# Paired LayerNorm chunks and one transfer for each pair of expert weight slices, in a hybrid encoder layer on eight cores

## The chip, the cores and the metric

The kernel runs on one Trainium2 chip, on 8 cores at once, one batch element to a core. Each core works alone: there is no exchange between them. The metric is the device time of the slowest core in microseconds. Two runs of the kernel before gave 4778.8 and 4773.87 us, with a median of 4776.34 us.

## The reference

One encoder layer with width 1024, for a sequence of 2048 tokens per core, in float32. In order:

```python
h = layer_norm(x, emb_ln_g, emb_ln_b)
u = h @ w_in                         # split for the two head groups
hg_out = hgrn2_group(...)            # gated linear recurrence, forward and backward
da_out = diff_attention_group(...)   # differential attention, 4 heads
mix = concat(hg_out, da_out) @ w_mix_out
h = layer_norm(ALPHA * h + mix, ...)
h = layer_norm(ALPHA * h + memory_cross_attention(h, mem, ...), ...)
# expert-choice MoE: each of 16 experts takes the 256 tokens with the largest affinity
a = silu(xs @ w_gate[e]) * (xs @ w_up[e])       # xs: 256 x 1024, w_gate, w_up: 1024 x 2048
y = (a @ w_down[e]) * gates                      # w_down: 2048 x 1024, scattered back to the tokens
h = layer_norm(ALPHA * h + moe(h), ln3_g, ln3_b)
```

A `layer_norm` subtracts the row's mean, divides by the root of its variance plus 1e-5, multiplies by g and adds b. The change touches the first LayerNorm (over x), the last one (whose result is the output), and the way in which w_gate and w_up reach the chip.

## The kernel before, in words

The program is written out in full as a list of operations, each with names of what it reads and writes. A planner (`Prog`) derives the semaphore waits from these names; it reorders nothing. So each engine, and each of the two queues that issue transfers (SP and POOL), works through its operations in the order in which the source adds them, and a waiting operation holds up everything behind it on its engine.

**First LayerNorm (lines 315 to 321).** The 2048 tokens are 16 chunks of 128. A chunk is loaded by SP into one of two buffers xt0 and xt1, in turn. `ln_chunk` (L286 to L301) makes it in place: two statistics (L288, L289), their aggregate (L290) and an addition (L291) on VectorE (DVE), Ln and Exp on ScalarE (ACT) for the reciprocal root (L292, L293), a small product on DVE (L294), two halves of the normalization on ACT (L296, L298), and then times g (L300) and plus b (L301) on DVE. `tm_to_fm` (L303) has TensorE (PE) transpose the chunk in two groups of four (L257) into PSUM banks 6 and 7; ACT copies the one bank out and DVE the other (L272, L273). The load of the chunk after next waits for these transposes, as it fills the same buffer.

**Middle stages.** Recurrence, attention, output projection with LayerNorm, cross-attention with LayerNorm, and the router. The two middle LayerNorms call `ln_chunk` too; their order is not part of the change.

**MoE (lines 898 to 954).** For each of 16 experts: 16 selection steps gather the 256 tokens by matmul (L901 and L903), they are transposed, and then 16 blocks of 128 hidden columns follow. A block k has three weight slices of 512 KB: gate, up and down (tiles `SR`, two sets that alternate, L923 to L925, all issued by POOL in the order gate, up, down). `ffn_front(k)` runs 8 gate matmuls (L926), 8 up matmuls (L928), Silu on ACT (L931) and the product on DVE (L932). `ffn_down(k)` runs 4 matmuls of 512 columns (L940). PE's order is front(k+1), then down(k). Between them `drain(1)`, three times per block, puts in one piece of the scatter of the expert before: either the making of a selection tile (L874, four transposes, a copy) or two matmuls and an addition into the accumulator `RA` (L884, L886).

POOL's order is gate(k), up(k), down(k), gate(k+1), up(k+1), down(k+1) and so on. down(k) fills a buffer that down(k-2) reads, so its transfer waits until the matmuls of down(k-2) are done, and gate(k+1) and up(k+1) stand behind it in POOL's queue. gate(k+1) and up(k+1) overwrite what front(k-1) reads, which PE finished before down(k-2).

**Last LayerNorm (lines 956 to 959).** 16 chunks from the accumulator through `ln_chunk` into xt0 and xt1 in turn; SP writes each to `out`.

All matmuls pass through the helper at L250, all transposes through L257, all transfers through L245.

Of the kernel before, what the change touches and what calls it, by code (L numbers as in the profile page):

```python
# [9 lines left out]
AF = mybir.ActivationFunctionType  # L10
ALU = mybir.AluOpType
# [5 lines left out]
LN_EPS = 1e-5  # L17
# [155 lines left out]
def build(stop=None):  # L173
# [3 lines left out]
    def din(name, shape):  # L177
        return nc.dram_tensor(name, list(shape), F32, kind="ExternalInput").ap()

    x_d = din("x", [T, D])  # L180
# [7 lines left out]
    wo_d = din("xa_wo", [D, D])  # L188
    wr_d = din("w_router", [D, 16])
    if stop is None or stop >= 6:  # L190
        wg_d = din("w_gate", [16, 16, 128, 1024])
        wu_d = din("w_up", [16, 16, 128, 1024])
        wd_d = din("w_down", [16, 2048, D])
    lng_d = din("ln_g", [4, D])
    lnb_d = din("ln_b", [4, D])
# [20 lines left out]
    with st:  # L216
        def sb(name, shape, dt=F32):
            return st.enter_context(nc.sbuf_tensor(name, list(shape), dt))
# [15 lines left out]
        gB = FA[:, 2048:3072]  # L234
        bB = FA[:, 3072:4096]
        xt = [FA[:, i * 1024:(i + 1) * 1024] for i in range(2)]
        stt = sb("stt", [128, 16])
        cols = sb("cols", [128, 64])
        ps = [st.enter_context(nc.psum_tensor("ps%d" % i, [128, 512], F32)) for i in range(8)]

# [3 lines left out]
        def dma(q, out, in_, r=(), w=(), outp=False):  # L244
            return P.add(q, lambda e: e.dma_start(out=out, in_=in_), r, w, dma=True, out=outp)  # L245
# [15 lines left out]
        def A(fn, r, w):  # L261
            return P.add("act", fn, r, w)

        def V(fn, r, w):
            return P.add("dve", fn, r, w)
# [16 lines left out]
        def load_ln(k):  # L282
            dma("sp", gB, lng_d[k].partition_broadcast(128), w=["gB"])
            dma("sp", bB, lnb_d[k].partition_broadcast(128), w=["bB"])

        def ln_chunk(src_lo, src_hi, rtok, dst, dtok, tmp, ttok, key):  # L286
            s6 = stt[:, 0:12].rearrange("p (a b) -> p a b", b=6)
            V(lambda e: e.bn_stats(s6[:, 0, :], src_lo), rtok, ["st6a"])  # L288
            V(lambda e: e.bn_stats(s6[:, 1, :], src_hi), rtok, ["st6b"])  # L289
            V(lambda e: e.bn_aggr(stt[:, 12:14], stt[:, 0:12]), ["st6a", "st6b"], ["mv"])  # L290
            V(lambda e: e.tensor_scalar(stt[:, 14:15], stt[:, 13:14], LN_EPS, None, ALU.add), ["mv"], ["rstd"])  # L291
            A(lambda e: e.activation(stt[:, 14:15], stt[:, 14:15], AF.Ln), ["rstd"], ["rstd"])  # L292
            A(lambda e: e.activation(stt[:, 14:15], stt[:, 14:15], AF.Exp, scale=-0.5), ["rstd"], ["rstd"])  # L293
            V(lambda e: e.scalar_tensor_tensor(stt[:, 15:16], stt[:, 12:13], -1.0, stt[:, 14:15], ALU.mult, ALU.mult),  # L294
              ["mv", "rstd"], ["nmr"])
            A(lambda e: e.activation(tmp[:, 0:512], src_lo, AF.Identity, bias=stt[:, 15:16], scale=stt[:, 14:15]),  # L296
              rtok + ["rstd", "nmr"], [ttok + "a"] + list(dtok))
            A(lambda e: e.activation(tmp[:, 512:1024], src_hi, AF.Identity, bias=stt[:, 15:16], scale=stt[:, 14:15]),  # L298
              rtok + ["rstd", "nmr"], [ttok + "b"] + list(dtok))
            V(lambda e: e.tensor_tensor(tmp, tmp, gB, ALU.mult), [ttok + "a", ttok + "b", "gB"], [ttok + "a", ttok + "b"])  # L300
            V(lambda e: e.tensor_tensor(dst, tmp, bB, ALU.add), [ttok + "a", ttok + "b", "bB"], dtok)  # L301

        def tm_to_fm(src, stok, tc, pbanks):  # L303
            for b in range(2):
# [8 lines left out]
            dma("sp", dbgB_d, RB[:, :].bitcast(F32), r=["DUMP"], outp=True)  # L313

        load_ln(0)
        for tc in range(16):
            xb = xt[tc % 2]
            dma("sp", xb[:, :], x_d[tc * 128:(tc + 1) * 128, :], w=["xt%d" % (tc % 2)])
            ln_chunk(xb[:, 0:512], xb[:, 512:1024], ["xt%d" % (tc % 2)], xb[:, :], ["xt%d" % (tc % 2)],
                     xb[:, :], "xt%d" % (tc % 2), "ln0")  # L320
            tm_to_fm(xb, ["xt%d" % (tc % 2)], tc, (6, 7))

        lbt = FA[0:16, 4096:4224]
        dma("sp", lbt, lb_d, w=["lbt"])
# [573 lines left out]
        for ex in range(16):  # L898
            for tc in range(16):
                sp_ = selp[tc % 2]  # L900
                V(lambda e, sp_=sp_, tc=tc, ex=ex: e.tensor_scalar(sp_, iotaf, posTM[:, tc * 16 + ex:tc * 16 + ex + 1], None, ALU.is_equal),  # L901
                  ["iotaf", "posTM"], ["selp%d" % (tc % 2)])
                pe([(ps[cc * 2 + db][:, :], sp_[:, cc * 128:(cc + 1) * 128], h2TM[:, tc, db * 512:(db + 1) * 512], tc == 0, tc == 15)  # L903
                    for cc in range(2) for db in range(2)], ["selp%d" % (tc % 2), "h2TM.%d" % tc], tk("ps", 0, 4))
            for cc in range(2):
                for db in range(2):
                    copy_any(xst3[:, cc, db * 512:(db + 1) * 512], ps[cc * 2 + db][:, :], ["ps.%d" % (cc * 2 + db)], ["xst.%d.%d" % (cc, db)])
            for cc in range(2):
                for jg in range(2):
                    pbk = 4 + jg  # L910
                    o3 = ps[pbk][:, :].rearrange("p (q c) -> p q c", c=128)
                    petr([(o3[:, q, :], xst3[:, cc, (jg * 4 + q) * 128:(jg * 4 + q + 1) * 128], ident[:, :]) for q in range(4)],
                         ["xst.%d.%d" % (cc, jg), "ident"], ["ps.%d" % pbk])
                    copy_any(xs3[:, jg * 4:jg * 4 + 4, cc * 128:(cc + 1) * 128], o3, ["ps.%d" % pbk], ["xsT.%d.%d" % (cc, jg)])

            def ffn_front(fb, ex=ex):
                sset = fb % 2
                o = 6144 + sset * 2048
                wgs = SR[:, o:o + 1024].rearrange("p (j c) -> p j c", c=128)
                wus = SR[:, o + 1024:o + 2048].rearrange("p (j c) -> p j c", c=128)  # L920
                wds = SR[:, 10240 + sset * 1024:10240 + (sset + 1) * 1024]
                wt = "WS%d" % sset
                dma("pool", SR[:, o:o + 1024], wg_d[ex, fb], w=[wt + "g"])  # L923
                dma("pool", SR[:, o + 1024:o + 2048], wu_d[ex, fb], w=[wt + "u"])
                dma("pool", wds, wd_d[ex][fb * 128:(fb + 1) * 128, :], w=[wt + "d"])  # L925
                pe([(ps[4][:, 0:256], wgs[:, j, :], xs3[:, j, :], j == 0, j == 7) for j in range(8)], [wt + "g"] + ["xsT.%d.%d" % (c_, g_) for c_ in range(2) for g_ in range(2)], ["ps.4"])  # L926
                drain(1)
                pe([(ps[5][:, 0:256], wus[:, j, :], xs3[:, j, :], j == 0, j == 7) for j in range(8)], [wt + "u"] + ["xsT.%d.%d" % (c_, g_) for c_ in range(2) for g_ in range(2)], ["ps.5"])  # L928
                sg_ = sgt2[sset]
                at_ = actT[sset]  # L930
                A(lambda e, sg_=sg_: e.activation(sg_, ps[4][:, 0:256], AF.Silu), ["ps.4"], ["sgt%d" % sset])  # L931
                V(lambda e, at_=at_, sg_=sg_: e.tensor_tensor(at_, sg_, ps[5][:, 0:256], ALU.mult),  # L932
                  ["sgt%d" % sset, "ps.5"], ["actT%d" % sset])
                drain(1)

            def ffn_down(fb):
                sset = fb % 2
                wds = SR[:, 10240 + sset * 1024:10240 + (sset + 1) * 1024]
                at_ = actT[sset]
                pe([(ps[cc * 2 + db][:, :], at_[:, cc * 128:(cc + 1) * 128], wds[:, db * 512:(db + 1) * 512], fb == 0, fb == 15)  # L940
                    for cc in range(2) for db in range(2)], ["actT%d" % sset, "WS%dd" % sset], tk("ps", 0, 4))
                drain(1)

            ffn_front(0)
            for fb in range(16):
                if fb + 1 < 16:
                    ffn_front(fb + 1)
                ffn_down(fb)
            drain(len(pending))
            for cc in range(2):  # L950
                for db in range(2):
                    copy_any(cd3[:, cc, db * 512:(db + 1) * 512], ps[cc * 2 + db][:, :], ["ps.%d" % (cc * 2 + db)], ["cd.%d.%d" % (cc, db)])
            pending = scatter_items(ex)
        drain(len(pending))
        load_ln(3)
        for tc in range(16):
            xb = xt[tc % 2]
            ln_chunk(acc[:, tc, 0:512], acc[:, tc, 512:1024], ["acc.%d.0" % tc, "acc.%d.1" % tc], xb[:, :], ["xt%d" % (tc % 2)], xb[:, :], "xt%d" % (tc % 2), "ln3")
            dma("sp", out_d[tc * 128:(tc + 1) * 128, :], xb[:, :], r=["xt%d" % (tc % 2)], outp=True)
        P.emit(nc)  # L960
    return nc

# [50 lines left out]
def _prep_inputs(inp):  # L1013
# [5 lines left out]
        "w_mix": f(inp["w_mix_out"])[0],  # L1019
        "xa_wq": f(inp["xa_wq"])[0], "xa_wk": f(inp["xa_wk"])[0], "xa_wv": f(inp["xa_wv"])[0], "xa_wo": f(inp["xa_wo"])[0],  # L1020
        "w_router": f(inp["w_router"])[0],
        "w_gate": _ffn_layout(f(inp["w_gate"])[0]), "w_up": _ffn_layout(f(inp["w_up"])[0]), "w_down": f(inp["w_down"])[0],
        "ln_g": np.stack([f(inp["emb_ln_g"]), f(inp["ln1_g"])[0], f(inp["ln2_g"])[0], f(inp["ln3_g"])[0]]),
        "ln_b": np.stack([f(inp["emb_ln_b"]), f(inp["ln1_b"])[0], f(inp["ln2_b"])[0], f(inp["ln3_b"])[0]]),
        "hg_lb": f(inp["hg_lb_logits"]).reshape(16, 128),
# [17 lines left out]
```

How the kernel before makes its waits and increments, by code:

```python
            def run(eng, e):  # L136
                for waits, op, s in plan[e]:
                    for sem, val in waits:
                        eng.wait_ge(sem, val)
                    ins = op.fn(eng)
                    if s is not None:
                        ins.then_inc(s[0], s[1])
                if e == "sp":
                    for sem, val in out_dmas:
                        eng.wait_ge(sem, val)
```

## Time and profile before

| | us |
|---|---|
| median of 2 runs | 4776.34 |
| the profiled execution, whole | 4776.83 |
| its span on core 7, the slowest | 4775.3 |
| spans of the eight cores | 4731.1 to 4775.3 |
| first LayerNorm, about | 12 to 174 |
| expert loop, from its first weight transfers | 2743 to 4657 |
| last LayerNorm, about | 4657 to 4775 |

The profile follows one execution on its slowest core. "PE" is matmul time, "PEld" the loading of the stationary operand, which lies beside it; DVE, ACT and POOL are the other engines, and POOLq and SPq their queues where they issue transfers. "PEclk" is the clock that was granted to TensorE as a share of full speed. "Landing" of a transfer is the time from its issue to the last of its data. Of the whole span PE is busy for 72%, DVE for 42%, ACT for 24% and POOL for 10%; what matters is read by stage.

### The profile page before, as it was taken

To read this page: it belongs to the slowest core of one execution; us is meant where nothing else is said; L and a number is where in the kernel's file an instruction comes from. 1 tells how busy PE (TensorE), PEld (TensorE's weight loads), DVE (VectorE), ACT (ScalarE), POOL (GpSimd) and SP (SyncE) were. 2 spreads that over 40 slices of the span, in tenths; PEclk is the share of its full clock that TensorE was granted. 3 is DMA by queue.
4 is the path that set the end of the run, shared out by engine and by line. 5 is a ranking of instruction groups with operands and counts; after the bars stand their busy time and mean duration, and the time that the engine had idled before them with its cause. 6 is when DMAs were issued, how large, how long until landed. Compare 5 with 4: busy or idle time off the path is not lost.

```text
span 4775.3 us, 49070 instructions; the slowest of 8 cores (4731.1 to 4775.3 us)
## 1 busy us (share of the span) xinstructions
PE 3420.5 (72%) x13899; PEld 2446.9 (51%) x13899; DVE 2019.7 (42%) x3551; ACT 1126.1 (24%) x1983; POOL 485.2 (10%) x861
## 2 busy tenths in 40 slices
PE   1466666658888889777687078888888888888860
PEld 1355555544535353465474056666666666666630
DVE  4343443435454545451143814443434433444435
ACT  2244444424242424321222001110111100111002
POOL 0000000000000000001000022222222222222200
PEclk9866656565656565676777589999999999999965
DMA  2211010020000000106200076666667766767721
GB/s 63 45 27 18 14 18 14 14 49 5 18 5 18 5 9 1 45 1 119 68 8 2 6 241 212 212 221 212 219 217 231 227 216 203 231 225 228 224 71 70
DMA packets 205375, 481.28 MB, mean 101 GB/s; under 512 B 16165, under 2 KB 99002, under 8 KB 204858
## 3 DMA queue, kind: packets, MB, share of 16 engines
q0 software_dynamic: 196112, 453.11, 32.1%
q1 hardware_dynamic: 9002, 25.05, 1.6%
q8 instruction: 121, 1.98, 0.2%
q14 instruction: 140, 1.15, 0.1%
HBM read 469.71 MB, written 8.39 MB: 100 GB/s over the span
## 4 chain that ended last, share of the span: by engine, by line
PE 48%; DVE 16%; DMA 15%; ACT 12%; issue 8%; DVEq 1%; ACTq 0%; POOL 0%; POOLq 0%; SPq 0%
PE ps L250 44%; DMA SR<-w_gate 11%; PE ps L257 4%; DMA SR<-w_up 2%; DVE FA L300 2%; DVE FA L301 2%; DVE FA L520 2%; DVE FA L826 1%; ACT FA L298 1%; ACT FA L296 1%; DVE SR L273 1%; ACT L430 1%; DVE stt L288 1%; DVE FA L432 1%; ACT L422 1%
## 5 line engine op out<-in xcount | busy, mean ns | idle before, releaser
L250 PE MATMUL ps<-SR 128*128 128x256 f32 (+4 forms) x8192 | 2001.2, 395 | 515.6 <-ACT SR L523 197.8
L250 PEld LDWEIGHTS ps<-SR 128*128 128x128 f32 (+1 forms) x8192 | 1363.7, 226 | 1125.4 <-issue 1056.5
L250 PE MATMUL ps<-RA,SR 128*128 128x512 f32 x1792 | 568.9, 485 | 78.5 <-DMA SR<-w_in 36.7
L257 PE MATMUL ps<-ident,FA 128*128 128x128 f32 (+1 forms) x1539 | 296.4, 333 | 414.5 <-DVE FA L301 204.3
L886 DVE TENSOR_TENSOR RA<-RA,ps 128x512 fp32r<-128x512 f32 x512 | 352.2, 688 | 499.6 <-PE ps L250 496.8
L250 PEld LDWEIGHTS ps<-RA,SR 128*128 128x128 f32 x1792 | 435.5, 247 | 191.8 <-issue 93.9
L257 PEld LDWEIGHTS ps<-ident,FA 128*128 128x128 f32 (+1 forms) x1539 | 207.0, 170 | 503.8 <-issue 491.6
L662 DVE TENSOR_TENSOR FA<-FA,SR 128x512 f32<-128x512 f32 x480 | 332.3, 692 | 199.0 <-ACT SR L655 168.8
L931 ACT ACTIVATE FA<-ps 128x256 f32<-128x256 f32 x256 | 98.7, 386 | 1054.8 <-PE ps L250 1049.9
L655 ACT ACTIVATE SR<-ps 128x512 fp32r<-128x512 f32 x512 | 275.9, 594 | 284.3 <-PE ps L250 278.8
L250 PE MATMUL ps<-RB,SR 128*128 128x512 f32 x1024 | 259.4, 415 | 33.6 <-DVE SR L901 33.2
L932 DVE TENSOR_TENSOR SR<-FA,ps 128x256 fp32r<-128x256 f32 x256 | 107.9, 421 | 382.6 <-PE ps L250 318.7
L250 PEld LDWEIGHTS ps<-RB,SR 128*128 128x128 f32 x1024 | 201.9, 200 | 91.4 <-issue 43.9
L245 POOL DMA_DIRECT2D SR<-w_down x256 | 135.8, 531 | 1012.7 <-PE ps L250 1006.5
L245 POOL DMA_DIRECT2D SR<-w_gate x256 | 135.4, 529 | 737.5 <-DVE SR L901 365.7
L272 ACT CAST SR<-ps 128x512 fp32r<-128x512 f32 (+1 forms) x150 | 85.6, 581 | 466.0 <-PE ps L257 321.4
L273 DVE CAST SR<-ps 128x512 fp32r<-128x512 f32 (+1 forms) x150 | 101.2, 683 | 216.2 <-PE ps L250 128.8
L901 DVE TENSOR_SCALAR SR<-smallp 128x256 fp32r<-128x256 f32 x256 | 89.0, 353 | 156.8 <-PE ps L250 156.6
L250 PE MATMUL ps<-SR,RB 128*128 128x512 f32 x512 | 155.2, 453 | 0.0
L245 POOL DMA_DIRECT2D SR<-w_in x40 | 35.0, 880 | 1081.6 <-PE ps L250 741.3
L245 POOL DMA_DIRECT2D SR<-w_up x256 | 137.7, 538 | 27.3 <-PE ps L250 13.6
L250 PE MATMUL ps<-SR,onesR 128*128 128x512 f32 x64 | 36.0, 606 | 135.1 <-ACT SR L676 69.1
(150 smaller groups left out, 2252.8 us busy)
## 6 DMA issues: line engine op xcount, KB each, us to landing
SR<-w_gate POOLq DMA_DIRECT2D x256, 512.0 KB, 5.8
SR<-w_up POOLq DMA_DIRECT2D x256, 512.0 KB, 6.6
SR<-w_down POOLq DMA_DIRECT2D x256, 512.0 KB, 5.1
SR<-w_in POOLq DMA_DIRECT2D x40, 512.0 KB, 5.2
FA<-x SPq DMA_DIRECT2D x16, 512.0 KB, 3.3
SR<-xa_wq POOLq DMA_DIRECT2D x16, 512.0 KB, 4.6
out<-FA SPq DMA_DIRECT2D x16, 512.0 KB, 2.6
SR<-w_sw POOLq DMA_DIRECT2D x8, 512.0 KB, 5.0
```

Of the source, the lines that this page charges most:

```text
L245: return P.add(q, lambda e: e.dma_start(out=out, in_=in_), r, w, dma=True, out=outp)
L250: ins = e.matmul(o, l, rh, start=s, stop=t)
L257: ins = e.transpose(o, i_, idn)
L273: return V(lambda e: e.tensor_copy(out, in_), r, w)
L300: V(lambda e: e.tensor_tensor(tmp, tmp, gB, ALU.mult), [ttok + "a", ttok + "b", "gB"], [ttok + "a", ttok + "b"])
L301: V(lambda e: e.tensor_tensor(dst, tmp, bB, ALU.add), [ttok + "a", ttok + "b", "bB"], dtok)
L520: V(lambda e, i=i, n=n, dl=dl: e.scalar_tensor_tensor(S[:, i + 1, :], S[:, i, :], dec[:, n:n + 1], dl, ALU.mult, ALU.add), ["S%d_%d" % (pa ...
L655: A(lambda e, Eb=ebs[h2], pb=bb[h2]: e.activation(Eb, ps[pb][:, :], AF.Exp, scale=0.125), ["ps.%d" % bb[h2]], [etk[h2]])
L662: V(lambda e, Z=Zacc[j], Eb=ebs[h2]: e.tensor_tensor(Z, Z, Eb.bitcast(F32), ALU.add), [etk[h2], ztok[j]], [ztok[j]])
L886: V(lambda e: e.tensor_tensor(acc_w[:, tc, db * 512:(db + 1) * 512], acc[:, tc, db * 512:(db + 1) * 512], ps[7][:, :], ALU.add), ["ps.7", ...
L931: A(lambda e, sg_=sg_: e.activation(sg_, ps[4][:, 0:256], AF.Silu), ["ps.4"], ["sgt%d" % sset])
L932: V(lambda e, at_=at_, sg_=sg_: e.tensor_tensor(at_, sg_, ps[5][:, 0:256], ALU.mult), ["sgt%d" % sset, "ps.5"], ["actT%d" % sset])
```

## The change

Three things are done.

- `w_gate` and `w_up` become one tensor `w_gu` in DRAM, in which the 128 columns of a block lie side by side: 128 rows of 2048 numbers (8 KB) for each expert and block. One transfer of 1 MB fills the gate and the up slice, and writes both names, so that the gate matmuls and the up matmuls both wait for it. The buffers, their number and the matmuls are what they were. The array is put together on the host, before the launch.
- `ln_chunk` becomes a generator that stops after each operation, with the scratch columns in `stt` doubled (`par` picks the set). A wrapper of the old name runs it through, for the two middle LayerNorms.
- The first and the last LayerNorm run two chunks at once: `interleave` takes one operation of each in turn. In the first, odd chunks transpose into PSUM banks 4 and 5.

```diff
-        wg_d = din("w_gate", [16, 16, 128, 1024])
-        wu_d = din("w_up", [16, 16, 128, 1024])
+        wgu_d = din("w_gu", [16, 16, 128, 2048])
...
-        stt = sb("stt", [128, 16])
+        stt = sb("stt", [128, 32])
...
+        def ln_chunk_gen(src_lo, src_hi, rtok, dst, dtok, tmp, ttok, par=0):
+            so = 16 * par
+            sx = "%d" % par
...
+            V(lambda e: e.bn_stats(s6[:, 0, :], src_lo), rtok, ["st6a" + sx])
+            yield
+            V(lambda e: e.bn_stats(s6[:, 1, :], src_hi), rtok, ["st6b" + sx])
+            yield
...
+        def interleave(*gens):
+            gens = [g for g in gens if g is not None]
+            while gens:
+                for g in list(gens):
+                    try:
+                        next(g)
+                    except StopIteration:
+                        gens.remove(g)
...
+        def ln0_chain(tc):
+            par = tc % 2
+            xb = xt[par]
+            xk = "xt%d" % par
+            dma("sp", xb[:, :], x_d[tc * 128:(tc + 1) * 128, :], w=[xk])
+            yield
+            yield from ln_chunk_gen(xb[:, 0:512], xb[:, 512:1024], [xk], xb[:, :], [xk], xb[:, :], xk, par)
+            tm_to_fm(xb, [xk], tc, (6, 7) if par == 0 else (4, 5))
+            yield
+
+        for tc in range(0, 16, 2):
+            interleave(ln0_chain(tc), ln0_chain(tc + 1))
...
-                dma("pool", SR[:, o:o + 1024], wg_d[ex, fb], w=[wt + "g"])
-                dma("pool", SR[:, o + 1024:o + 2048], wu_d[ex, fb], w=[wt + "u"])
+                dma("pool", SR[:, o:o + 2048], wgu_d[ex, fb], w=[wt + "g", wt + "u"])
...
+        def ln3_chain(tc):
...
+            yield from ln_chunk_gen(acc[:, tc, 0:512], acc[:, tc, 512:1024], ["acc.%d.0" % tc, "acc.%d.1" % tc], xb[:, :], [xk], xb[:, :], xk, par)
+            dma("sp", out_d[tc * 128:(tc + 1) * 128, :], xb[:, :], r=[xk], outp=True)
+            yield
+
+        for tc in range(0, 16, 2):
+            interleave(ln3_chain(tc), ln3_chain(tc + 1))
```

On POOL, in the expert loop, this stood before (the names d_pool are the semaphores of earlier transfers, c_pe is a wait for PE):

```order
118 L245 DMA SR<-w_down 128x1024 [waits d_pool3,c_pe,d_pool9]
119 L245 DMA SR<-w_gate 128x1024 [waits d_pool4,d_pool0]
120 L245 DMA SR<-w_up 128x1024 [waits d_pool5,d_pool1]
121 L245 DMA SR<-w_down 128x1024 [waits d_pool6,c_pe,d_pool2]
122 L245 DMA SR<-w_gate 128x1024 [waits d_pool7,d_pool3]
123 L245 DMA SR<-w_up 128x1024 [waits d_pool8,d_pool4]
```

and this stands there now:

```order
113 L244 DMA SR<-w_down 128x1024 [waits d_pool0,c_pe,d_pool4]
114 L244 DMA SR<-w_gu 128x2048 [waits d_pool1,d_pool5]
115 L244 DMA SR<-w_down 128x1024 [waits d_pool2,c_pe,d_pool6]
116 L244 DMA SR<-w_gu 128x2048 [waits d_pool3,d_pool7]
117 L244 DMA SR<-w_down 128x1024 [waits d_pool4,c_pe,d_pool8]
```

Three issues per block have become two; the wait for PE is still at the down slice, ahead of the gate and up slices of the next block.

On DVE, at the start of the first LayerNorm (stt is the scratch, FA holds xt0, xt1, g and b, RA the transposed result), one chunk and the start of the next before:

```order
L288 BN_STATS stt<-FA 128x6
L289 BN_STATS stt<-FA 128x6
L290 BN_AGGR stt<-stt 128x2
L291 TENSOR_SCALAR stt<-stt 128x1
L294 SCALAR_TENSOR_TENSOR stt<-stt 128x1
L300 TENSOR_TENSOR FA<-FA 128x1024
L301 TENSOR_TENSOR FA<-FA 128x1024
L273 CAST RA<-ps 128x4x128
```

and a pair of chunks now:

```order
L290 BN_STATS stt<-FA 128x6 x2
L292 BN_STATS stt<-FA 128x6 x2
L294 BN_AGGR stt<-stt 128x2 x2
L296 TENSOR_SCALAR stt<-stt 128x1 x2
L302 SCALAR_TENSOR_TENSOR stt<-stt 128x1 x2
L310 TENSOR_TENSOR FA<-FA 128x1024 x2
L312 TENSOR_TENSOR FA<-FA 128x1024 x2
L272 CAST RA<-ps 128x4x128 x2
```

Every operation of a chunk is now followed by the same operation of the other chunk, and the second statistic of the first chunk stands behind the first statistic of the second. In the last LayerNorm the order is the same, without the copy.

## Rows read from the trace of the kernel before

**Rows 1.** Busy time by stage, core 7: stretch, us; engines; PEclk, DMA share, GB/s.
```profile
12.00:174.00 162.00, 31.42 (x131) 25.49 (x131) 77.36 (x128) 43.16 (x81) 0.00 (x0) 1.00 0.14 48
...
2765.00:2853.00 88.00, 57.85 (x309) 49.00 (x309) 6.75 (x16) 7.44 (x17) 23.26 (x44) 0.86 0.81 261
...
2883.00:2960.00 77.00, 63.46 (x353) 48.77 (x354) 32.71 (x60) 6.66 (x16) 22.38 (x42) 0.98 0.85 272
...
4657.00:4775.00 118.00, 0.00 (x0) 0.00 (x0) 67.14 (x113) 33.78 (x65) 0.00 (x0) 0.50 0.18 71
```

**Rows 2.** Waits in the expert loop, 2765 to 4560: total us, times, longest.
```profile
PE ps L250 <- DMA SR<-w_gate: 193.9, 157, 4.8
PE ps L250 <- DMA SR<-w_up: 10.7, 15, 1.2
```

**Rows 3.** The page, transfers: count, KB each, median us from issue to landing.
```profile
SR<-w_gate POOLq DMA_DIRECT2D x256, 512.0 KB, 5.8
SR<-w_up POOLq DMA_DIRECT2D x256, 512.0 KB, 6.6
SR<-w_down POOLq DMA_DIRECT2D x256, 512.0 KB, 5.1
...
FA<-x SPq DMA_DIRECT2D x16, 512.0 KB, 3.3
```

**Rows 4.** Timeline of two blocks: start, us, engine, operation, idle before and releaser.
```profile
3145.83 0.53 POOL L245 DMA_DIRECT2D SR<-w_down  x1 [3.86 <-PE ps L250]
...
3146.38 0.53 POOL L245 DMA_DIRECT2D SR<-w_gate  x1
...
3146.64 1.65 PE L250 MATMUL ps<-SR 128*128 128x256 f32 x10 [0.67 <-DMA SR<-w_gate]
3146.94 0.53 POOL L245 DMA_DIRECT2D SR<-w_up  x1
...
3151.96 0.53 POOL L245 DMA_DIRECT2D SR<-w_down  x1 [4.50 <-PE ps L250]
...
3157.84 2.60 PE L250 MATMUL ps<-SR 128*128 128x256 f32 x18 [0.48 <-DMA SR<-w_gate]
```

**Rows 5.** The down transfers of one expert, twice: count, first and last start.
```profile
L245 POOL DMA_DIRECT2D SR<-w_down x14: 528/528/531, 3341.8 to 3417.0; - x14
L245 POOL DMA_DIRECT2D SR<-w_down x14: 528/528/531, 3798.8 to 3874.2; - x14
```

**Rows 6.** Timeline, the last LayerNorm: one chunk and the start of the next.
```profile
4672.83 0.69 DVE L288 BATCH_NORM_STATS2 stt<-RA 128x6 f32<-128x512 f32 x1
4673.43 0.68 DVE L289 BATCH_NORM_STATS2 stt<-RA 128x6 f32<-128x512 f32 x1
4674.21 0.21 DVE L290 BATCH_NORM_AGGREGATE stt<-stt 128x2 f32<-128x12 f32 x1
...
4675.63 0.81 ACT L296 ACTIVATE FA<-RA,stt 128x512 f32<-128x512 f32 x1 [0.36 <-DVE stt L294]
4676.53 0.81 ACT L298 ACTIVATE FA<-RA,stt 128x512 f32<-128x512 f32 x1
4677.45 1.23 DVE L300 TENSOR_TENSOR FA<-FA 128x1024 f32<-128x1024 f32 x1 [1.92 <-ACT FA L298]
4678.78 1.23 DVE L301 TENSOR_TENSOR FA<-FA 128x1024 f32<-128x1024 f32 x1
4679.92 0.69 DVE L288 BATCH_NORM_STATS2 stt<-RA 128x6 f32<-128x512 f32 x1
```

**Rows 7.** Timeline, the first LayerNorm: end of one chunk and start of the next.
```profile
140.22 1.23 DVE L301 TENSOR_TENSOR FA<-FA 128x1024 f32<-128x1024 f32 x1
141.60 1.94 PE L257 MATMUL ps<-ident,FA 128*128 128x128 f32 x8 [8.03 <-DVE FA L301]
...
143.64 0.69 DVE L273 CAST RA<-ps 128x512 fp32r<-128x512 f32 x1 [2.19 <-PE ps L257]
143.70 10.31 SPq L245 DMA_DIRECT2D FA<-x  x2
```

More of the change, by code:

```diff
@@ L284, in load_ln @@
             dma("sp", bB, lnb_d[k].partition_broadcast(128), w=["bB"])
-        def ln_chunk(src_lo, src_hi, rtok, dst, dtok, tmp, ttok, key):
[L287 to L301, printed above, removed]
@@ new lines, in ln_chunk_gen @@
+        def ln_chunk_gen(src_lo, src_hi, rtok, dst, dtok, tmp, ttok, par=0):
+            so = 16 * par
+            sx = "%d" % par
+            s6 = stt[:, so:so + 12].rearrange("p (a b) -> p a b", b=6)
+            mean, var, rstd, nmr = (stt[:, so + 12:so + 13], stt[:, so + 13:so + 14], stt[:, so + 14:so + 15], stt[:, so + 15:so + 16])
+            V(lambda e: e.bn_stats(s6[:, 0, :], src_lo), rtok, ["st6a" + sx])
+            yield
+            V(lambda e: e.bn_stats(s6[:, 1, :], src_hi), rtok, ["st6b" + sx])
+            yield
+            V(lambda e: e.bn_aggr(stt[:, so + 12:so + 14], stt[:, so:so + 12]), ["st6a" + sx, "st6b" + sx], ["mv" + sx])
+            yield
+            V(lambda e: e.tensor_scalar(rstd, var, LN_EPS, None, ALU.add), ["mv" + sx], ["rstd" + sx])
+            yield
+            A(lambda e: e.activation(rstd, rstd, AF.Ln), ["rstd" + sx], ["rstd" + sx])
+            yield
+            A(lambda e: e.activation(rstd, rstd, AF.Exp, scale=-0.5), ["rstd" + sx], ["rstd" + sx])
+            yield
+            V(lambda e: e.scalar_tensor_tensor(nmr, mean, -1.0, rstd, ALU.mult, ALU.mult), ["mv" + sx, "rstd" + sx], ["nmr" + sx])
+            yield
+            A(lambda e: e.activation(tmp[:, 0:512], src_lo, AF.Identity, bias=nmr, scale=rstd),
+              rtok + ["rstd" + sx, "nmr" + sx], [ttok + "a"] + list(dtok))
+            yield
+            A(lambda e: e.activation(tmp[:, 512:1024], src_hi, AF.Identity, bias=nmr, scale=rstd),
+              rtok + ["rstd" + sx, "nmr" + sx], [ttok + "b"] + list(dtok))
+            yield
+            V(lambda e: e.tensor_tensor(tmp, tmp, gB, ALU.mult), [ttok + "a", ttok + "b", "gB"], [ttok + "a", ttok + "b"])
+            yield
+            V(lambda e: e.tensor_tensor(dst, tmp, bB, ALU.add), [ttok + "a", ttok + "b", "bB"], dtok)
+            yield
@@ L303, in tm_to_fm @@
+        def ln_chunk(src_lo, src_hi, rtok, dst, dtok, tmp, ttok, key):
+            for _ in ln_chunk_gen(src_lo, src_hi, rtok, dst, dtok, tmp, ttok, 0):
+                pass
+        def interleave(*gens):
[6 more added lines that the diff above has]
+                        gens.remove(g)
         def tm_to_fm(src, stok, tc, pbanks):
@@ L315, in build @@
         load_ln(0)
[L316 to L321, printed above, removed]
+        def ln0_chain(tc):
[3 more added lines that the diff above has]
+            dma("sp", xb[:, :], x_d[tc * 128:(tc + 1) * 128, :], w=[xk])
+            yield
+            yield from ln_chunk_gen(xb[:, 0:512], xb[:, 512:1024], [xk], xb[:, :], [xk], xb[:, :], xk, par)
+            tm_to_fm(xb, [xk], tc, (6, 7) if par == 0 else (4, 5))
+            yield
+        for tc in range(0, 16, 2):
+            interleave(ln0_chain(tc), ln0_chain(tc + 1))
         lbt = FA[0:16, 4096:4224]
@@ L955, in build @@
         load_ln(3)
[L956 to L959, printed above, removed]
+        def ln3_chain(tc):
+            par = tc % 2
+            xb = xt[par]
+            xk = "xt%d" % par
+            yield from ln_chunk_gen(acc[:, tc, 0:512], acc[:, tc, 512:1024], ["acc.%d.0" % tc, "acc.%d.1" % tc], xb[:, :], [xk], xb[:, :], xk, par)
+            dma("sp", out_d[tc * 128:(tc + 1) * 128, :], xb[:, :], r=[xk], outp=True)
+            yield
+        for tc in range(0, 16, 2):
+            interleave(ln3_chain(tc), ln3_chain(tc + 1))
         P.emit(nc)
@@ L1021, in _prep_inputs @@
         "w_router": f(inp["w_router"])[0],
-        "w_gate": _ffn_layout(f(inp["w_gate"])[0]), "w_up": _ffn_layout(f(inp["w_up"])[0]), "w_down": f(inp["w_down"])[0],
+        "w_gu": np.concatenate([_ffn_layout(f(inp["w_gate"])[0]), _ffn_layout(f(inp["w_up"])[0])], axis=-1),
+        "w_down": f(inp["w_down"])[0],
         "ln_g": np.stack([f(inp["emb_ln_g"]), f(inp["ln1_g"])[0], f(inp["ln2_g"])[0], f(inp["ln3_g"])[0]]),
```

## The prediction, made before the changed kernel was run

> **What bounds the kernel now.** I read four views in this order: busy time by stage, then for each touched stage the waits, the transfers' landings and the timeline. All sums are made against the profiled execution (4776.83 us whole, 4775.3 us span), which stands 0.5 us above the median of 4776.34; I treat the two as the same.
>
> The first LayerNorm takes 162 us, with DVE busy for 77 and ACT for 43; the last takes 118, with 67 and 34 [rows 1]. No engine is full: each chunk is one chain that hops between DVE and ACT, and the next chunk's operations stand behind it in both queues. In the last one a chunk repeats every 4679.92 - 4672.83 = 7.09 us [rows 6].
>
> The expert loop is the long stage. In the block part of an expert, PE is busy for 63.5 of 77 us and the transfer engines for 85% [rows 1], so neither is full. What PE waits for is the gate slice: 193.9 us in 157 waits, against 10.7 us for the up slice [rows 2]. The reason is in the timeline [rows 4]. When down(k-2) ends, POOL issues the transfers down(k), gate(k+1) and up(k+1), 0.55 us apart. PE then does front(k) and down(k-1) and needs gate(k+1). At 3151.96 the down slice is issued, and at 3157.84 the gate matmuls of the next block but one start, after a wait: 5.9 us later.
>
> So there is a loop over two blocks. Call L the time from POOL's issue of a down slice to the start of the gate matmuls that wait for the gate slice behind it, and W the time from the start of a front to the next issue of a down slice. The start of front(k+1) is the start of front(k-1) plus W plus L. Two blocks take L + W, as long as L is longer than W. The medians give L = 0.55 + 5.8 = 6.35 us [rows 3, 4], W is 3151.96 - 3146.64 = 5.3 us [rows 4], and half their sum is 5.8 us. Measured over 13 steps of one expert: (3417.0 - 3341.8) / 13 = 5.78 and (3874.2 - 3798.8) / 13 = 5.80 [rows 5]. The loop explains the block time, so what moves L moves the kernel.
>
> **The merged transfer.** It removes 256 issues of 0.53 us on POOL. POOL is not waited for, except that up(k+1) is issued 0.55 us after gate(k+1). It takes away the 10.7 us of waits for up slices. It adds one wait: the gate matmuls now start when the last byte of the up slice is there, not of the gate slice.
>
> The gate slice lands 0.55 + 5.8 = 6.35 us after the down slice's issue, the up slice 1.10 + 6.6 = 7.7 us, and the down slice itself 5.1 us [rows 3, 4]. The spacing is 1.25 and 1.35 us for 512 KB each. That is much wider than the 0.55 us between issues: the three transfers stand in line for the 16 transfer engines, and an earlier issue of the up half brings nothing. So I let the merged transfer land when the up slice landed, 7.7 us after the down slice's issue. L grows by 1.35, and half of that, 0.67 us, goes on each block. Before, the up slice's later landing was hidden behind the gate matmuls and one piece of the scatter; now nothing hides it.
>
> Count: blocks 0 and 1 are loaded during the gather, which hides them. 14 blocks of 16 experts are left: 224 x 0.67 = 150 us. From it go the 10.7 us of up waits. Some blocks do not wait at all (157 waits for 224 blocks; a part of the rest belongs to the same loop, since one block of a pair can carry the wait for both, a part has PE as its bound where the pieces of the scatter are long): I take 14 us off. **+125 us.** Bounds: if larger rows travel faster and the last byte comes 0.4 us sooner, L grows by 0.95, which gives 106 - 25 = +80. If every block takes all of it, and nothing is absorbed, +150. Should PE's own work be the bound more often than I think, up to a half goes away: +60 is my lower end.
>
> The down slice still lands before it is needed: its wait comes after front(k+1), which now starts later. Both queues' other waits (semaphores of ten issues before, now five blocks back rather than three) are for transfers long done.
>
> The Trainium skill, "DMA: Bandwidth & Descriptors" (Anatomy of one DMA), speaks for the change: it fits a transfer by about 2.0 us fixed plus its bytes over 436 GB/s, and advises batches of 1 MiB. By it two transfers of 512 KB one behind the other cost 6.4 us and one of 1 MB 4.4 us, and L would shrink where I let it grow. The rows speak against it here: 1.3 us of spacing is all that a second transfer costs, so the fixed part is already shared.
>
> **TensorE's clock.** With a longer wait per pair of blocks PE is idle more. In the first expert, which has no scatter, PE is busy for 57.9 of 88 us and its granted clock is 0.86; in the second it is busy for 63.5 of 77 us at 0.98 [rows 1]. A lower mean is a mix of stretches at 2.4 and at 1.2 GHz. After the change a block has the same 4.8 us of PE work (63.5 us over 77 us, at 5.8 us per block) in about 6.45, a share of 74%, about halfway between 66% and 82%. A clock of about 0.93 in place of 0.98 lengthens the part of W that is matmul, 4.8 us, by some 0.25, half of which shows: 0.12 x 224 = 27 us. But part of the longer wait falls into blocks that already run at half clock. I take **+15 us**; bounds 0 (the waits stay short enough, as most are now) and +60 (below).
>
> **The last LayerNorm.** A pair as now ordered: four statistics, 0.60 us apart, 2.4; from the aggregate to the first normalization 4675.63 - 4674.21 = 1.4, with 0.1 for the doubled small steps; then ACT's four halves at 0.81, of which the first chunk's second half is the third: 2 x 0.81 + 0.92 = 2.5 until DVE's first long product; then four long operations at 1.14 (the distance of L301 to the next, independent operation): 4.6 [rows 6]. Sum 11.0 us against 2 x 7.09 = 14.2. Eight pairs: **-25 us**. The write of a buffer is over well before the next pair's first normalization, 5 us after.
>
> **The first LayerNorm.** Here the two buffers become free at the end of the pair, and the loads of the next pair, which were hidden behind the other chunk, are exposed. From the start of the first L301: transposes start 1.4 us later, SP issues the load 143.70 - 141.60 = 2.1 us after that [rows 7], and it lands after 3.3 [rows 3]: 6.8. The second chunk's transposes follow the first's 1.94 us of PE work; its data is there at 8.7, and DVE, which has its first statistic second in its queue, waits 1.3 us more than the statistics alone would take. The rest of the pair, to the first L301, is 2.4 + 1.5 + 2.5 + 2 x 1.14 = 8.7. A pair is 6.8 + 1.3 + 8.7 = 16.8 us. Now two chunks take 162 / 8 = 20.2 us [rows 1]. Seven steps save 7 x 3.4 = 24, and the first pair, whose loads are early, about 4 more: **-28 us**. Bounds: 0, if the reload takes 3 us longer; -40, if it takes 1.5 us less.
>
> **Sum:** +125 + 15 - 25 - 28 = +87 us. 4776 + 87 = 4863 us, 1.8% slower.
>
> **Rivals.** (A) The merged transfer costs nothing, and the kernel gets faster. Its mechanism: the 1 MB transfer, whose descriptors POOL writes in one go 0.55 us sooner and whose rows are twice as long, lands when the gate slice used to, 6.35 us after the down slice's issue. That is the point from which it decides: below it, each block gains. Only the LayerNorm terms remain, -53 less 10 of up waits: about 4715 us. For it speaks that the up half's issue moves; against it the 1.3 us spacing and the transfer engines' share of 85%. Chance 0.12.
>
> (B) It gains much: the fixed part of one transfer disappears, and the merged transfer lands as fast as a lone down slice, 5.1 us after its issue. L falls to 5.65, by 0.7 us; 224 x 0.35 = 78 us less, with the LayerNorms 4645 us. The Trainium skill's fit, above, points this way. Chance 0.05.
>
> (C) The clock tips: the longer waits drop PE to 1.2 GHz in every expert as often as in the first (clock 0.86). W grows by 4.8 x (0.98 / 0.86 - 1) = 0.67 us, T by 0.33, 75 us over 224 blocks in place of my 15: 4923 us. "TensorE: Matmul & The Clock Gate" of the Trainium skill (HAM oscillation) describes just this: a wait for data after each tile throws the clock back every time. For it speaks the first expert; against it that its PE share, 66%, is well below what I expect. Chance 0.13.
>
> (D) The first LayerNorm gains nothing, because of the exposed reload: 4891 us. Chance 0.07.
>
> My own forecast has 0.63, with 4815 to 4900 as its own range. Differences of under 2% (95 us: 4681 to 4872) are about what a measurement of this kernel cannot tell from no change. In my forecast some 4 in 10 lie above 4872: 0.25. With (C) 0.11, and (D) 0.04, slower by over 2% has 0.40; (B) gives faster 0.05; 0.55 is left for same. The range goes from 4765 to 4925: it leaves out (A) and (B) and a little above (C).
>
> **What would show it.** In the changed kernel, waits of PE for w_gu of 300 us or more in place of 194; a landing of w_gu of about 7.2 us from its own issue; down slices of an expert 6.4 to 6.6 us apart; a granted clock between 0.90 and 0.97 in the blocks; 11.0 us per pair in the last LayerNorm and 16.8 in the first, with DVE waiting for x. A landing of w_gu under 6 us from its issue would make the forecast wrong, and so would blocks that stay at 5.8 us although it lands late: then PE's own work, not the two-block loop, sets the pace.

## The result, and where the time went

The changed kernel takes 4826.08 us in the median (4800.39 to 4893.9, 11 runs), the kernel before, run again beside it, 4743.38 us (4718.53 to 4794.32, 10 runs). The ratio is 1.0155, with a 95% interval from 1.0114 to 1.0196: about 74 us slower. In some executions the cores of one die, or of both, run at a lower granted clock and take some per cent longer; the medians here and below count every execution, the ratios only those without it. The forecast was 4863 us and +87 us. The two runs and the profile from which it was made lay at the upper end of what the kernel before shows, so the difference is the better comparison, not the absolute time. The profiled execution took 4805.13 us, its slowest core being core 1.

The slow cores of the two profiles are different ones, so I compare stages as means over the eight cores, from the first and last instruction of each stage on each core:

| us, mean of eight cores | before | after |
|---|---|---|
| end of the first LayerNorm | 173.4 | 150.9 |
| from there to the first down transfer of the experts | 2534 | 2518 |
| first to last down transfer (expert loop) | 1837 | 1932 |
| from there to the last LayerNorm's table load | 96 | 98 |
| last LayerNorm, from its table load | 116.0 | 87.4 |
| span | 4757 | 4787 |

Two stages got shorter by 22.5 and 28.6 us, one longer by 95. The middle part is not touched by the change; it differs by 16 us, and three of the kernels below have 2515, 2516 and 2518. In the profile of before, cores 6 and 7 had a granted clock of 0.63 in it, against 0.68 or 0.69 on cores 0, 1, 2, 4 and 5, and took 2561 and 2569 us where these five took 2504 to 2531. In the same profile, four cores (0, 1, 4, 5) had a granted clock of 0.83 to 0.85 in the expert loop and took 1850 to 1860 us for it; the other four, at 0.94 to 0.96, took 1821 in the mean. At like clocks the loop's cost is therefore nearer to 111 us.

Waits in the expert loop after, core 1 (total us, times, longest), which answer to [rows 2] (core 7 of before):

```profile
PE ps L249 <- DMA SR<-w_gu: 300.6, 163, 6.9
PE ps L249 <- DMA SR<-w_down: 2.7, 2, 1.6
```

The transfers of the page after (KB each, median us to landing), which answer to [rows 3]:

```profile
SR<-w_gu POOLq DMA_DIRECT2D x256, 1024.0 KB, 6.8
SR<-w_down POOLq DMA_DIRECT2D x256, 512.0 KB, 4.6
...
FA<-x SPq DMA_DIRECT2D x16, 512.0 KB, 4.7
```

PE waits for the merged slices for 301 us where it waited 194 for the gate slice. They land 0.55 + 6.8 = 7.35 us after the down slice's issue; the gate slice had landed after 6.35. As means over the eight cores the two landings are 7.3 and 6.3 us.

A stretch of the timeline after, PE and POOL (start, us, engine, operation, idle before and releaser), answers to [rows 4]:

```profile
3225.96 1.19 PE L249 MATMUL ps<-SR 128*128 128x256 f32 x8 [2.95 <-DMA SR<-w_gu]
...
3232.07 0.53 POOL L244 DMA_DIRECT2D SR<-w_down  x1 [8.16 <-PE ps L249]
3232.62 0.53 POOL L244 DMA_DIRECT2D SR<-w_gu  x1
...
3239.88 8.69 PE L249 MATMUL ps<-SR 128*128 128x256 f32 x44 [2.68 <-DMA SR<-w_gu]
3246.01 0.53 POOL L244 DMA_DIRECT2D SR<-w_down  x1 [8.22 <-PE ps L249]
```

The loop can be read off: a down slice is issued at 3232.07 and the merged slice behind it, and 7.8 us later, at 3239.88, the matmuls that need it start. 6.1 us after that, at 3246.01, the next down slice but one is issued (the one between them is at 3236.71). Two blocks take 13.9 us. One of them carries the whole wait (2.7 us), the other none.

The down transfers of one expert (count, first and last start) and the busy time of that stretch (PE, PEld, DVE, ACT, POOL; clock, transfer share, GB/s), against [rows 5] and the third line of [rows 1]:

```profile
L244 POOL DMA_DIRECT2D SR<-w_down x14: 528/528/531, 3314.1 to 3399.3; - x14
```
```profile
3314.00:3399.00 85.00, 64.19 (x346) 49.66 (x344) 32.71 (x60) 6.67 (x16) 13.75 (x26) 0.96 0.69 238
```

85.2 / 13 = 6.55 us per block in place of 5.8; PE does the same work, 64 us, in 85. The transfer share fell from 0.85 to 0.69, so the rate of the transfer engines is not the bound either.

The last LayerNorm after, one pair and the start of the next, against [rows 6]:

```profile
4713.26 1.28 DVE L290 BATCH_NORM_STATS2 stt<-RA 128x6 f32<-128x512 f32 x2
...
4716.17 1.28 ACT L298 ACT_TABLE_LOAD   x1 [22.25 <-DVE stt L296]
...
4720.64 2.36 DVE L310 TENSOR_TENSOR FA<-FA 128x1024 f32<-128x1024 f32 x2 [2.32 <-ACT FA L307]
4722.92 2.35 DVE L312 TENSOR_TENSOR FA<-FA 128x1024 f32<-128x1024 f32 x2
...
4725.19 1.28 DVE L290 BATCH_NORM_STATS2 stt<-RA 128x6 f32<-128x512 f32 x2
```

11.93 us, less 1.28 for a table load that only the first pair has: 10.65 us per pair. Two chunks took 14.2 before.

The first LayerNorm after, between two pairs, against [rows 7]:

```profile
40.36 2.35 DVE L312 TENSOR_TENSOR FA<-FA 128x1024 f32<-128x1024 f32 x2
41.73 3.65 PE L256 MATMUL ps<-ident,FA 128*128 128x128 f32 x16 [14.00 <-DVE FA L312]
...
43.75 2.04 SPq L244 DMA_DIRECT2D FA<-x  x2
...
48.80 0.69 DVE L290 BATCH_NORM_STATS2 stt<-FA 128x6 f32<-128x512 f32 x1 [2.63 <-DMA FA<-x]
50.05 0.69 DVE L290 BATCH_NORM_STATS2 stt<-FA 128x6 f32<-128x512 f32 x1 [0.55 <-DMA FA<-x]
...
58.14 2.35 DVE L312 TENSOR_TENSOR FA<-FA 128x1024 f32<-128x1024 f32 x2
```

DVE waits twice per pair for x, as foreseen. The first statistic comes 48.80 - 40.36 = 8.4 us after the first L312, not 6.8: the load is issued at 43.75, as late as foreseen, and 5.05 us go by from there, not 3.3. This pair takes 58.14 - 40.36 = 17.8 us; the mean over the pairs and cores is 17.5, where 16.8 was forecast.

### The profile page after: what moved, and what is told of

Same layout as the page of the kernel before. It is cut to its first block, busy times and chain, and to the rows that moved or that the text cites. A ratio compares the mean times of both kernels' runs of the same rounds, so it can differ in the third digit from the quotient of the medians.

```text
span 4803.6 us, 48008 instructions; the slowest of 8 cores (4765.3 to 4803.6 us)
## 1 busy us (share of the span) xinstructions
PE 3363.4 (70%) x13899; PEld 2429.4 (51%) x13899; DVE 2012.3 (42%) x3551; ACT 1119.6 (23%) x1983; POOL 347.3 (7%) x605
## 4 chain that ended last, share of the span: by engine, by line
PE 46%; DMA 18%; DVE 15%; ACT 11%; issue 9%; DVEq 0%; POOL 0%; ACTq 0%; POOLq 0%; SPq 0%
PE ps L249 42%; DMA SR<-w_gu 15%; PE ps L256 4%; DVE FA L551 2%; DVE FA L857 1%; DVE FA L312 1%; DVE FA L310 1%; DVE SR L272 1%; DMA FA<-x 1%; ACT L461 1%; DVE FA L463 1%; ACT L453 1%; ACT FA L307 1%; ACT SR L554 1%; DVE stt L292 1%
## 5 line engine op out<-in xcount | busy, mean ns | idle before, releaser
L249 PE MATMUL ps<-SR 128*128 128x256 f32 (+4 forms) x8192 | 2023.9, 400 | 631.9 <-DMA SR<-w_gu 300.9
L249 PEld LDWEIGHTS ps<-SR 128*128 128x128 f32 (+1 forms) x8192 | 1403.0, 233 | 1222.7 <-issue 1148.1
L249 PE MATMUL ps<-RA,SR 128*128 128x512 f32 x1792 | 526.3, 456 | 79.9 <-DMA SR<-w_in 35.8
L249 PEld LDWEIGHTS ps<-RA,SR 128*128 128x128 f32 x1792 | 400.0, 227 | 187.7 <-issue 94.5
L244 POOL DMA_DIRECT2D SR<-w_gu x256 | 135.5, 529 | 749.0 <-PE ps L249 380.4
L249 PE MATMUL ps<-SR,RB 128*128 128x512 f32 x512 | 144.6, 428 | 0.0
L310 DVE TENSOR_TENSOR FA<-FA 128x1024 f32<-128x1024 f32 x64 | 77.0, 1224 | 96.2 <-ACT FA L307 96.2
```

Source lines behind the costliest of these rows:

```text
L249: ins = e.matmul(o, l, rh, start=s, stop=t)
```

## The experiments

Every kernel was timed against the kernel before on the same chip. The rows of the second and third experiment are from cores whose granted clock in the expert loop was 0.91 to 0.94.

**The pairs without the merged transfer.** The change, with

```diff
-                dma("pool", SR[:, o:o + 2048], wgu_d[ex, fb], w=[wt + "g", wt + "u"])
+                dma("pool", SR[:, o:o + 1024], wg_d[ex, fb], w=[wt + "g"])
+                dma("pool", SR[:, o + 1024:o + 2048], wu_d[ex, fb], w=[wt + "u"])
```

> The change without its merged transfer: gate and up slices come by two transfers again, the LayerNorm pairs stay. In the profiles of before and of the change the first LayerNorm shrank by 22.5 us and the last by 28.6 us, as means over the eight cores, and the expert loop grew by 95 us. My theory (three independent terms): about 50 us faster than before, ratio 0.989, expert loop from its first to its last down transfer 1837 us as before. Rival (the pairing also costs or gains something elsewhere, by the clock for example): a ratio of 1.00, or a middle part other than 2518 to 2534 us.

Measured: 4695.72 us against 4800.59, ratio 0.9865 (0.9805 to 0.9926). Stages: first LayerNorm to 151.8, middle 2515, expert loop 1815, last LayerNorm 87.4. Its waits, core 7:

```profile
PE ps L250 <- DMA SR<-w_gate: 193.5, 155, 4.8
PE ps L250 <- DMA SR<-w_up: 14.0, 20, 1.1
```

The pairing alone is a gain of 1.35%, with the waits of the expert loop as before. The stages say the same with less noise: their two LayerNorm terms are 50 us, or 1.1%. This kernel, at a clock of 0.94 to 0.96 in the loop on all cores, is also the cleanest base for the loop: 1932 - 1815 = 117 us is what the merged transfer costs in it.

**The merged transfer without the pairs.** The kernel before, with the reverse of that edit.

> The kernel before with the merged 1 MB transfer alone. My theory: all of the loss is here, expert loop about 1932 us, some 95 us over before, ratio 1.020; down transfers of an expert 6.4 to 6.5 us apart; waits for the merged transfer of 270 to 300 us. Rival (the loss comes from the pairing or from the middle of the kernel): ratio 1.00.

Measured: 4880.81 us, ratio 1.0248 (1.0178 to 1.0319). On cores 0 to 3, at a clock of 0.93 to 0.94 in the loop, the expert loop is 1905 to 1919 us, down slices come 6.41 us apart in the mean, and on core 3:

```profile
PE ps L249 <- DMA SR<-w_gu: 270.9, 166, 5.3
```

The loss is here, by the ratio all of it. By the stage it is 1913 us in the mean of these four cores against 1821 on the four cores of before that had a like clock: 92 us, somewhat less than the 111 to 117 of the whole change. The two parts multiply to 0.9865 x 1.0248 = 1.011, by the ends of their intervals 0.998 to 1.024, which holds the 1.0155 of the whole.

**Two transfers, but the gate matmuls wait for both.** The kernel before with one name more in a list:

```diff
-... [wt + "g"] + ["xsT.%d.%d" ...], ["ps.4"])
+... [wt + "g", wt + "u"] + ["xsT.%d.%d" ...], ["ps.4"])
```

> The kernel before with its two transfers, but the gate matmuls also wait for the up slice. Nothing of the transfers changes. Theory (the last byte): the up slice lands 1.1 + 6.4 = 7.5 us after the down slice's issue where the merged transfer lands 0.55 + 6.7 = 7.25, so the loop over two blocks grows as in the change or a little more: step of 6.45 to 6.6 us, expert loop 1930 to 1955 us, ratio about 1.02. Rival (the 1 MB transfer is itself slower or collides with the down slice, whatever waits for it): steps stay at 5.9 us, ratio 1.00. A mixture would show a step between them.

Measured: 4896.94 us, ratio 1.0266 (1.0184 to 1.0348). Cores 4 to 7, at a clock of 0.91 to 0.92 in the loop, have steps of 6.50 to 6.72 us. Waits on core 7, and its transfers:

```profile
PE ps L250 <- DMA SR<-w_up: 314.4, 164, 5.5
PE ps L250 <- DMA SR<-w_down: 8.2, 7, 2.5
```
```profile
SR<-w_gate POOLq DMA_DIRECT2D x256, 512.0 KB, 5.7
SR<-w_up POOLq DMA_DIRECT2D x256, 512.0 KB, 6.4
SR<-w_down POOLq DMA_DIRECT2D x256, 512.0 KB, 4.9
```

This kernel has the transfers of the kernel before, byte for byte and in the same order, and the loss of the merged kernel. So the later start of the gate matmuls is enough for the loss; the size of the transfer is not needed for it. The two ratios, 1.0266 and 1.0248, are not told apart. The step here is some 0.2 us longer. The landings account for about half of that: the up slice lands 7.5 us after the down slice's issue (mean of cores 4 to 7), the merged transfer of the second experiment 7.3 (mean of cores 0 to 3), and half of the difference goes on each block.

**The merged transfer ahead of the down slice.** The change, with POOL's order turned. The down slice of block k is issued in the front of block k+1, after the merged one:

```diff
-                dma("pool", wds, wd_d[ex][fb * 128:(fb + 1) * 128, :], w=[wt + "d"])
+                for f_ in ([fb - 1] if 0 < fb < 15 else [14, 15] if fb == 15 else []):
+                    s_ = 10240 + (f_ % 2) * 1024
+                    dma("pool", SR[:, s_:s_ + 1024], wd_d[ex][f_ * 128:(f_ + 1) * 128, :], w=["WS%dd" % (f_ % 2)])
```

> The change, but POOL issues the merged transfer of block k+1 ahead of the down slice of block k, so it no longer stands behind the wait for down(k-2) and starts when front(k-1) is done, and ahead of the down slice in the line of transfers. Theory (the loop over two blocks through POOL's queue): the wait for the merged transfer goes nearly away, PE's own work of 5.2 to 5.3 us becomes the step, the expert loop falls by 13 x 15 x 1.2 = 240 us from 1932 to about 1700 us, and the kernel to about 0.96 of before. Rival (the transfer engines' rate or the fixed landing time bounds the block): the step stays above 6 us, ratio 1.01 to 1.02. Second rival (waits move to the down slice, which is now issued later): waits for w_down of over 100 us and a step near 5.9 us, ratio about 0.99.

Measured: 4621.36 us, ratio 0.9638 (0.9541 to 0.9735); expert loop 1704 us. On core 7:

```profile
PE ps L249 <- DMA SR<-w_gu: 122.5, 103, 5.4
PE ps L249 <- DMA SR<-w_down: 10.4, 11, 1.5
```
```profile
L244 POOL DMA_DIRECT2D SR<-w_down x14: 528/528/531, 3229.2 to 3301.6; - x14
```
```profile
3229.00:3302.00 73.00, 61.78 (x346) 47.09 (x344) 32.69 (x60) 6.65 (x16) 13.64 (x26) 1.00 0.90 290
```

The step is 5.57 us here and 5.40 in the mean of the cores. The merged transfer lands as late after its issue as before (7.0 us in the median), but it is issued one ffn_down and one piece of the scatter sooner, and of a wait that is 287 us in the mean of the cores of the change 109 are left. The bound was the place in POOL's queue behind the wait for down(k-2). A part of the gain is clock: the loop's granted clock is 0.97 here and 0.93 in the change, and PE's busy time in it 1463 us in place of 1520. The second rival, a wait moved to the down slice, did not come. My expectation that the wait would nearly vanish was too good: 89 to 123 us are left.

**Everything together, with four x buffers.** As the one before, and in the first LayerNorm:

```diff
-            xb = xt[par]
-            xk = "xt%d" % par
+            xb = xt[par] if tc % 4 < 2 else FA[:, 4096 + par * 1024:5120 + par * 1024]
+            xk = "xt%d" % (tc % 4)
```

(the small tables that stood in that place move to `smallp`).

> The change with the merged transfer issued ahead of the down slice (as in the experiment before) and with four x buffers in the first LayerNorm in place of two. Theory: the two gains add: 0.964 of before from the reordering with the pairs, and some 21 us more from the first LayerNorm, ratio 0.960, about 4600 us where before is 4800. Rival: the loads of x were not what the pairs waited for, ratio 0.964.

Measured: 4564.39 us against 4769.01, ratio 0.9619 (0.9578 to 0.966). The first LayerNorm ends at 127.7 us and the expert loop takes 1707. The ratios of this kernel and of the one before overlap; that the buffers bring 23 us is shown by the stage and not by the ratio.

**The same, with two transfers again.**

> The same as e5_all, but gate and up slices by two transfers. It asks whether the merge is worth anything once the two-block loop is cut. Theory (the gate matmuls should wait for no more than the gate slice): the waits of 110 us that the reordered kernel still has for the merged transfer fall to 30 to 60 us, the step from 5.4 to 5.2 us or so, and the kernel is 30 to 60 us faster than e5_all, ratio 0.95. Rival (fewer issues on POOL and longer rows pay): equal to e5_all or slower, ratio 0.96 or above.

Measured: 4507.44 us against 4769.01, ratio 0.9501 (0.9444 to 0.9558). The expert loop takes 1650 us. On core 2, the slowest:

```profile
PE ps L250 <- DMA SR<-w_down: 37.8, 32, 2.4
PE ps L250 <- DMA SR<-w_up: 13.7, 19, 1.6
PE ps L250 <- DMA SR<-w_gate: 10.1, 19, 1.4
```
```profile
L245 POOL DMA_DIRECT2D SR<-w_down x14: 528/528/531, 3207.0 to 3273.1; - x14
```
```profile
3207.00:3273.00 66.00, 61.22 (x346) 47.92 (x345) 32.70 (x60) 6.66 (x16) 19.52 (x37) 1.00 1.06 312
```

It is the fastest of all: 57 us ahead of the one with the merged transfer, from the loop (1707 to 1650). Against the first experiment, which has the same two transfers in the old order, the loop is 165 us shorter (1815 to 1650). The step is 5.08 us. PE is now busy for 61 of 66 us, and the transfer engines' packets fill the stretch (a share of 1.06; above 1, so packets of one engine overlap in the record). Which of the two sets the 5.08 us is not shown. The merge is worth nothing even where the queue's wait is gone: with two transfers the slice that is needed first can arrive first. That each of them waits for its own buffer only, and not for both, may add to it; the trace does not divide the two.

**Four x buffers alone, on the change.**

> The change with four x buffers in the first LayerNorm, nothing else. Theory (the exposed reload sets the pair): DVE no longer waits for x after the first pair, a pair takes 5.7 + 8.5 = 14.2 us in place of 17 to 19, and the first LayerNorm ends at about 130 us in place of 151. Rival (the chain through transposes and copies sets it): it ends at 145 us or later.

Measured: 4795.68 us, ratio 1.01 (1.0064 to 1.0137). The first LayerNorm ends at 127.4 us in the mean, in place of 150.9. Three rows of DVE, core 7, a pair and the next:

```profile
71.86 1.28 DVE L290 BATCH_NORM_STATS2 stt<-FA 128x6 f32<-128x512 f32 x2
...
80.25 2.35 DVE L312 TENSOR_TENSOR FA<-FA 128x1024 f32<-128x1024 f32 x2
...
85.86 1.28 DVE L290 BATCH_NORM_STATS2 stt<-FA 128x6 f32<-128x512 f32 x2
```

14.0 us per pair, with no wait for x between pairs (14.5 in the mean over pairs and cores). In the change, DVE's waits for x after the first pair add up to 22.8 us per core, here to 0.6. The exposed reload cost 23 us of what the pairing could give.

## Why the prediction held, step by step

**The two-block loop.** Right. It was the argument on which the sign rested: the wait of PE is for L, the last byte of the gate slice after the down slice's issue, and half of what L gains is paid per block. L went from 6.35 to 7.35 us and the step, as a mean over the cores, from 5.88 to 6.46: 0.58, where half of 1.0 is 0.5. The experiment with the additional wait shows the same without any change to the transfers.

**The size of the merged term.** Too large: +125 and +15 for the clock were forecast, 111 to 117 us were measured for both. The step that was off is that the merged transfer lands when the up slice had landed, at 7.7 us; it lands at 7.35. A part of that comes with the blocks being further apart, whatever the transfers are: in the experiment with two transfers and the additional wait the up slice lands at 1.10 + 6.4 = 7.5 us. The down slice, which the change leaves as it is, moved as well, from 5.0 us before to 4.6 after (means over the cores). The rest, some 0.15 us, is what the merging itself can have brought; in that experiment the cores spread by more than this (7.4 to 7.7 us). That a burst finds a freer line when the one before is longer past would explain the first part; no run tests it by itself. A landing time that was read under load is not a constant of the transfer; I held it fixed while I changed the load.

**The clock.** Its size can't be told from the rest. The step grew by 0.58 us where half of L's growth is 0.5; the 0.08 us between them would be 18 us over 224 blocks, but that difference of two means is too small to be called the clock's. The loop's clock is 0.92 to 0.94 on the cores of the change and 0.94 to 0.96 in the kernel with the pairs alone; I had guessed 0.93 against 0.98 for the block part. PE's busy time in the loop rose from 1494 us (mean of the latter) to 1520: 26 us, and part of it is on the path. Rival C, in which the clock tips to 0.86, did not come.

**The last LayerNorm.** -25 forecast, -28.6 measured; the pair takes 10.65 us, not 11.0.

**The first LayerNorm.** -28 forecast, -22.5 measured. The mechanism, a reload that is exposed at the end of a pair, is shown by the waits and by the kernel with four buffers. The size was off for the same reason as above: I took 3.3 us for the landing of x, from loads that came one at a time; two loads one behind the other have a median of 4.7 us. A pair takes 17.5 us in place of the 16.8 forecast, and seven times the difference is the 5 us that are missing. Rival D (no gain there) was wrong, but its mechanism took 23 us.

**Rivals A and B.** Both needed the merged transfer to land within 6.35 us of the down slice's issue; it landed at 7.35. The Trainium skill's rule, that a transfer costs about 2.0 us fixed plus its bytes over 436 GB/s ("DMA: Bandwidth & Descriptors", Anatomy of one DMA), is for one transfer from POOL's queue, and no run here has one alone. The nearest are the loads of x of the kernel before, which SP issues one at a time: 3.3 us measured, where the rule would give 3.2, an estimate. The rule does not price a transfer that stands behind another. Here two transfers in line cost 1.3 us more than one, as [rows 3] show, and merging them gave 0.3 us or less of landing time for 1.0 us of a later first use.

**The sum.** +87 forecast, +74 by the ratio. With the terms as measured it is 117 - 22.5 - 28.6 = 66 us, or 1.4%, inside the interval of 1.1 to 2.0%. That the LayerNorms' sum came out so near, -53 forecast and -51 measured, is luck: one gain was put 3.6 us too small and the other 5.5 us too large.

## What to carry to other kernels

Before transfers are merged, ask which byte the consumer needs first: if transfers already queue, the merge saves little, and every consumer then waits for the last byte. When an engine waits for a transfer that no engine seems to limit, look at what stands ahead of it in the issuing queue; here a wait for another buffer's readers held back slices whose own buffer was free, and turning the issues round shortened the expert loop by 228 us with the merged transfer (1932 to 1704) and by 165 with two (1815 to 1650). When two chains that share double buffers are run at once, both buffers fall free together, and the reload that was hidden is exposed: pair the chains and double the buffers.

## What was not expected of the hardware

The landing of one and the same 512 KB transfer moved with the spacing of the bursts and with its place in them: as means over the cores, 5.0 us for the down slice with blocks of 5.9 us, 4.6 with blocks of 6.5, and 6.6 in the kernel that issues it behind the merged slice. On core 2 of the fastest kernel the three slices land after 6.1, 6.0 and 5.9 us in the median of the run, and the stretch of 66 us quoted above moves 312 GB/s, the highest rate of any stretch quoted here; the other seven cores move 198 to 311 GB/s in it.
